# The value projection of the dilated attention, from plain fp32 operands to split parts of activations and weights

## The chip, the cores and the metric

The kernel runs as one launch on one core of a Trainium2 chip. The metric is the time of one execution on the device in microseconds (us). The profile gives one execution, recorded by the hardware profiler: the duration of single instructions on TensorE (PE; its weight loads are listed apart as PEld), VectorE (DVE), ScalarE (ACT) and GpSimd (POOL), the waits between them, the DMA transfers, and the clock granted to TensorE.

## The reference

Three transformer-like blocks over 512 tokens of width 1024 stand one behind the other. The change is in the third. Its input is normed, multiplied by one large matrix and cut up; the queries and keys of twelve heads get a norm and a partial rotation, the values get neither:

```python
h = _rmsnorm(x, g_mix[l])
proj = h @ w_in[l]
q_a, k_a, v_a, cx, cb, cc, q_m, gate_logits = jnp.split(proj, IN_SPLITS, axis=-1)
q_a = _partial_rope(_rmsnorm(q_a.reshape(b, s, ATTN_HEADS, HEAD_DIM), g_qn_attn[l]), cos, sin)
k_a = _partial_rope(_rmsnorm(k_a.reshape(b, s, ATTN_HEADS, HEAD_DIM), g_kn_attn[l]), cos, sin)
v_a = v_a.reshape(b, s, ATTN_HEADS, HEAD_DIM)
```

`v_a` is 512 tokens by 768 columns, from 1024 inputs. The attention works on interleaved subsequences (every fourth token for the second group of heads), so the kernel keeps tokens in classes: class r holds tokens r, r+4, r+8 and so on. Then come a gated convolution from `cx`, `cc` and `cb`, a cross-attention, three gated branches, an output product and a mixture of 32 experts.

## The kernel before, in words

Most products here are computed from split parts. An fp32 operand is written as a high part plus a low part, both stored as float32r, and the product is the sum of three matmuls: high by high, high by low, low by high (`split_product`, L650 to L652). ScalarE writes the high part of a weight tile (L524, 128 x 1024 elements) and GpSimd subtracts it from the weights to get the low part (L547). Two, for some products three, buffers take the parts in turn: a high part is written when the matmuls that used the same buffer before are done. `weights_ahead` on ScalarE writes the next high parts as soon as their buffers are free, but only within a run of products that are all split (`run_of`); a product that is not split ends the run.

The value projection `va` was such a product. `product_rows` computes it with the roles of the operands exchanged, so that tokens lie on the partitions of the result: the activations are the stationary operand (128 x 128), the weights the moving one (256 columns). The activations of class m are the view `by_class(PLAIN[k])[:, m, :]`: of the 512 fp32 numbers in a row, every fourth, so neighbouring columns of the stationary operand lie 16 bytes apart. There are three column chunks of 256, four token classes and eight input tiles: 96 matmuls of plain fp32, each of which TensorE runs as two instruction pairs of a weight load and a matmul. Behind each of the twelve results PE runs one step of the rotation (`rope_pe`: one 128x512 matmul at L1585, eight 64x128 at L1595), which VectorE finishes (L1603 to L1608). ScalarE copies each result out of its PSUM bank (L1830). Four banks take the results in turn.

Ahead of `va` stand the products `qa` and `ka`, six tiles each, from split parts; behind it comes a loop over 18 tiles of `cx`, `cc` and `cb` (`conv_half_pe`, L1693 to L1695), woven with 16 units of the dilated attention. The order on every engine is that of the program, and engines wait for each other by semaphores. The weights come by DMA from SyncE's queue into a ring of two slots (`load_weights`), and a slot is loaded again when its last use is past.

Of the kernel before, what the change touches and what calls it, by code (L numbers as in the profile page):

```python
# [198 lines left out]
def program(nc, a, out, phases, known):  # L199
# [3 lines left out]
    with ctx:  # L203
# [9 lines left out]
        def mark(name, key, by=1):  # L213

            s = sem(name)
            given[GROUP.get(name, name)] += by
            assert (name, key) not in marked, (name, key)
            marked[name, key] = given[GROUP.get(name, name)]
            return s, by
# [104 lines left out]
        def lin(*args, **kw):  # L324
            plan.append(Lin(*args, **kw))
# [46 lines left out]
        if "C" in phases:  # L372
            wi = a.w_in_2[0]
            lin("ck", a.w_mem_kv_2[0][:, 0:512], 512)
            lin("cv", a.w_mem_kv_2[0][:, 512:1024], 512, kind="row", rows=MT, w=256)
            lin("cq", wi[:, 4608:5120], 512, split=True)
            lin("qa", wi[:, 0:768], 768, split=True)
            lin("ka", wi[:, 768:1536], 768, split=True)
            lin("cov", None, 512, kind="attn", w=512)
            lin("va", wi[:, 1536:2304], 768, kind="row", rows=TT, w=256)  # L380
            for n, c in (("cx", 2304), ("cc", 3840), ("cb", 3072)):
                lin(n, wi[:, c:c + 768], 768, split=True, evac="act" if n == "cx" else "dve")
            for b, (w, k) in enumerate(((a.w_proj_attn_2, 256), (a.w_proj_conv_2, 768),
                                        (a.w_proj_mem_2, 512))):
                lin(f"gate{b}", wi[:, 5120 + b * D:5120 + (b + 1) * D], D, split=True)
                lin(f"proj{b}", w[0], D, k=k, w=(1024, 256, 512)[b], evac="dve", split=True)
            lin("wout2", a.w_out_2[0], D, evac="dve", split=True)
# [82 lines left out]
        for L in plan:  # L470
            run += bool(L.chunks) and not L.split
            split0[L.name] = len(split_uses)
            for n in range(len(L.chunks)):
                if not L.split:
                    chunk_uses.append(("products_done", last_use(L, n)))
                    continue
                kg, c0, ww = L.chunks[n]
                for j in range(ww // P):
                    t = c0 // P + j
                    split_uses.append((L.name, t) if kg == L.kt // L.kc - 1 else (L.name, t, kg))  # L480
                    split_from.append((chunk0[L.name] + n, L.kc, ww, j))
                    run_of.append(run)
                chunk_uses.append(("weights_split", len(split_uses) - 1))

        parts_slot, slot_before, region_free, last_in = [], [], {}, {}
        for s in range(len(split_uses)):
            two = split_uses[s][0] in ("r", "k_", "v_", "cq", "qa", "ka", "cx", "cc", "cb")
            order_ = [i for i in range(2 if two else 3)]
            i = min(order_, key=lambda i: last_in.get(i, -1))
            parts_slot.append(i)  # L490
            slot_before.append(last_in.get(i))
            last_in[i] = s
# [5 lines left out]
        def weight_parts(s):  # L498

            if parts_slot[s] == 2:  # L500
                v = third_parts.rearrange("p a (k n) -> p a k n", k=8)
            else:
                v = WP[:, 2 + parts_slot[s], :].rearrange("p (a k n) -> p a k n", a=2, k=8)
            kc = split_from[s][1]
            return v[:, 0, 0:kc], v[:, 1, 0:kc]

        def loaded_part(s):

            g, kc, ww, j = split_from[s]
            raw = Wr[:, g % RING, 0:kc * ww].rearrange("p (k n) -> p k n", k=kc)  # L510
            return raw[:, :, j * P:(j + 1) * P]

        highs = [0]
# [1289 lines left out]
        def second_act(act, prev):  # L1803
# [19 lines left out]
            for n in range(12):  # L1823
                take_head(act, 4 + n, "qa" if n < 6 else "ka", n % 6, tile(n),
                          pc("qn" if n < 6 else "kn"), turned_)
                own_step_act(act, n)
            head_root_act(act, 2)
            for j in range(12):
                ps = take_product(act, "va", j)
                nc.scalar.activation(VA[:, j % TT, (j // TT) * 256:(j // TT + 1) * 256],  # L1830
                                     ps[:, 0:256], ACT.Copy).then_inc(
                    *mark("products_read_by_act", ("va", j)))
            first_highs(act, "cx", 2)
            for i in range(len(CONV) + 1):
                if 2 <= i < NU + 2:
# [23 lines left out]
        def second_pe(pe):  # L1859
# [18 lines left out]
            def with_rope(t):  # L1878
                if t == 0:
                    head_sums_pe(pe, 15)  # L1880
                rope_pe(pe, t)

            product_rows(pe, "va", lambda k, m: by_class(PLAIN[k])[:, m, :], lambda k: [],
                         then=with_rope)
            for i in range(len(CONV)):
                if 2 <= i < NU + 2:
                    dil_turn_pe(pe, i - 2)
# [7 lines left out]
            for b in range(3):  # L1895
# [3 lines left out]
            pe.wait_ge(*at("loaded_router1", 0))  # L1899
            product(pe, "wout2", parts(0, 8), low_ready("merged"),  # L1900
                    then=lambda t: t and router_pe(pe, t - 1))

        def second_dve(dve):
            if "B" not in phases:
# [1788 lines left out]
        def _(pool):  # L3693
# [46 lines left out]
            if "C" in phases:  # L3740
# [10 lines left out]
                for n, (w, c, k) in enumerate(((a.w_router_group_2, 0, 4),  # L3751
# [4 lines left out]
                    *mark("loaded_router_bias", 0, 16))  # L3756
                pool.dma_start(BR[:, 4:36], a.b_router_expert_2.broadcast_to([P, 32])).then_inc(
                    *mark("loaded_router_bias2", 0, 16))
                for n in ("cq", "qa", "ka", "cx", "cc", "cb", "gate0", "proj0", "gate1", "proj1",
                          "gate2", "proj2", "wout2"):  # L3760
                    split_weights(pool, n)

# [142 lines left out]
```

## Time and profile before

| | us |
|---|---|
| median of three runs | 3077.6 |
| lowest, highest | 3070.44, 3086.82 |
| the profiled execution | 3072.67 |
| its span | 3070.8 |
| PE busy in the span | 2927.3 (95%) |
| DVE, ACT, POOL busy | 1352.9, 992.0, 832.1 |
| chain that ended last, share of PE | 81% |

The span goes from the first to the last recorded instruction; the execution is 1.87 us longer than its span. The page counts an engine as busy from the start of an instruction to its modelled end. Matmuls are pipelined, so the duration of one (0.39 us for 128x512) is longer than the distance to the start of the next; where PE is the bound, the distance between starts is what counts. In the timeline a row with a count x16 merges sixteen instructions, and its second column is the time from the first start to the last end.

### The profile page before, as it was taken

What the parts mean: (1) busy time and instruction counts of PE and PEld (TensorE: products, weight loads), DVE (VectorE), ACT (ScalarE), POOL (GpSimd) and SP (SyncE); (2) the same over time, 40 slices, a digit from 0 to 9 for tenths busy, and PEclk for the clock granted to TensorE, in tenths of its full rate; (3) what the DMA queues carried; (4) which work ended last, traced back from release to release, by engine and by line L of the source; (5) the groups of instructions that cost most, each with busy time, mean ns of one, the idle gap of its engine ahead of it and who ended that gap; (6) DMA issues with size and microseconds to landing.
All of it is one profiled execution on the core that took longest, in us unless ns stands there. A gap on an engine that the chain in (4) does not pass through costs nothing.

```text
span 3070.8 us, 37968 instructions
## 1 busy us (share of the span) xinstructions
PE 2927.3 (95%) x15772; PEld 2114.8 (69%) x15772; DVE 1352.9 (44%) x2277; ACT 992.0 (32%) x1599; POOL 832.1 (27%) x431
## 2 busy tenths in 40 slices
PE   8999999999997899999999998999999999999996
PEld 6687778886585786877888777787788773333332
DVE  4443230113788754143201124043522348887884
ACT  4454342333752333344423334313332320000000
POOL 3123234443231000322444322202244421211110
PEclk9999999999998999999999999999999999999998
DMA  3241222322120003321323222111133359999995
GB/s 128 95 148 59 69 83 96 96 96 81 42 86 12 2 2 104 110 69 55 104 97 99 85 97 83 55 50 58 58 97 96 145 203 419 407 396 403 409 413 217
DMA packets 207402, 416.43 MB, mean 136 GB/s; under 512 B 16358, under 2 KB 186374, under 8 KB 194304
## 3 DMA queue, kind: packets, MB, share of 16 engines
q1 hardware_dynamic: 190992, 389.05, 34.6%
q0 software_dynamic: 16096, 24.94, 2.4%
q8 instruction: 126, 2.06, 0.3%
q14 instruction: 44, 0.36, 0.0%
q10 hardware_dynamic: 144, 0.01, 0.0%
HBM read 501.70 MB, written 16.79 MB: 169 GB/s over the span
## 4 chain that ended last, share of the span: by engine, by line
PE 81%; DVE 7%; DMA 7%; ACT 3%; issue 2%; POOL 1%; SPq 0%; ACTq 0%; DVEq 0%; POOLq 0%
PE product_banks L650 14%; PE product_banks L652 14%; PE product_banks L651 14%; PE product_banks L2361 7%; PE product_banks L2391 4%; DMA A<-in_w_down 4%; PE product_banks L745 2%; PE product_banks L618 2%; DMA X<-in_w_down 1%; PE product_banks L1693 1%; PE stat_bank L877 1%; PE score_banks L1285 1%; PE product_banks L1694 1%; PE product_banks L1695 1%; PE product_banks L1306 1%
## 5 line engine op out<-in xcount | busy, mean ns | idle before, releaser
L547 POOL TENSOR_TENSOR Wr_parts<-Wr,Wr_parts 128x1024 fp32r<-128x1024 f32 (+3 forms) x223 | 524.0, 2351 | 1049.1 <-ACT Wr_parts L524 1049.0
L651 PE MATMUL product_banks<-A_parts,Wr_parts 128*128 128x512 f32 x1480 | 578.5, 391 | 0.0
L524 ACT ACTIVATE Wr_parts<-Wr 128x1024 fp32r<-128x1024 f32 (+3 forms) x223 | 228.6, 1027 | 640.5 <-PE product_banks L652 589.1
L2443 DVE STREAM_TRANSPOSE Wr<-Wr 32x128 f32<-32x128 f32 (+1 forms) x752 | 388.0, 516 | 16.3 <-DMA Wr<-token_rows,from_row 5.1
L2361 PE MATMUL product_banks<-A,Wr 128*64 128x512 f32 x1328 | 338.6, 599 | 8.4 <-DMA A<-in_w_up 7.2
L651 PEld LDWEIGHTS product_banks<-A_parts,Wr_parts 128*128 128x128 f32 x1480 | 279.6, 189 | 57.9 <-issue 1.0
L650 PE MATMUL product_banks<-H_parts,Wr_parts 128*128 128x512 f32 x744 | 296.1, 398 | 3.7 <-POOL Wr_parts L547 3.5
L650 PE MATMUL product_banks<-A_parts,Wr_parts 128*128 128x512 f32 x736 | 290.6, 395 | 6.7 <-DVE A_parts L560 4.7
L652 PE MATMUL product_banks<-H_parts,Wr_parts 128*128 128x512 f32 x744 | 290.7, 391 | 0.0
L652 PE MATMUL product_banks<-A_parts,Wr_parts 128*128 128x512 f32 x736 | 287.8, 391 | 0.0
L547 POOL TENSOR_TENSOR shared_con_parts<-Wr,shared_con_parts 128x1024 fp32r<-128x1024 f32 (+3 forms) x83 | 191.2, 2303 | 343.6 <-ACT shared_con_parts L524 343.5
L2361 PEld LDWEIGHTS product_banks<-A,Wr 128*64 128x64 f32 x1328 | 122.5, 139 | 214.2 <-issue 212.5
L651 PE MATMUL product_banks<-A_parts,shared_con_parts 128*128 128x512 f32 x592 | 231.2, 391 | 0.0
L2577 DVE SCALAR_TENSOR_TENSOR A<-product_banks,SC 128x512 f32<-128x512 f32 x64 | 44.2, 691 | 420.4 <-PE product_banks L652 404.6
L2391 PE MATMUL product_banks<-A,Wr 128*64 128x512 f32 x656 | 172.0, 599 | 15.2 <-DMA A<-in_w_down 10.2
L650 PEld LDWEIGHTS product_banks<-A_parts,Wr_parts 128*128 128x128 f32 x736 | 139.1, 189 | 41.3 <-DVE A_parts L560 7.3
L524 ACT ACTIVATE shared_con_parts<-Wr 128x1024 fp32r<-128x1024 f32 (+3 forms) x83 | 84.5, 1018 | 251.7 <-PE product_banks L652 237.3
L650 PEld LDWEIGHTS product_banks<-H_parts,Wr_parts 128*128 128x128 f32 x744 | 140.6, 189 | 34.8 <-POOL Wr_parts L547 4.3
L652 PEld LDWEIGHTS product_banks<-H_parts,Wr_parts 128*128 128x128 f32 x744 | 140.3, 189 | 29.6
L652 PEld LDWEIGHTS product_banks<-A_parts,Wr_parts 128*128 128x128 f32 x736 | 138.8, 189 | 29.3
L2391 PEld LDWEIGHTS product_banks<-A,Wr 128*64 128x64 f32 x656 | 61.3, 138 | 119.4 <-issue 117.2
L2427 ACT ACTIVATE Wr<-product_banks 128x512 f32<-128x512 f32 x48 | 26.1, 594 | 336.7 <-PE product_banks L2391 336.7
(539 smaller groups left out, 4742.0 us busy)
## 6 DMA issues: line engine op xcount, KB each, us to landing
A<-in_w_gate SPq DMA_DIRECT2D x29, 2048.0 KB, 14.1
A<-in_w_up SPq DMA_DIRECT2D x28, 2048.0 KB, 19.2
A<-in_w_down SPq DMA_DIRECT2D x28, 2048.0 KB, 21.5
Wr<-in_m_w_up SPq DMA_DIRECT2D x32, 1024.0 KB, 5.2
Wr<-in_m_w_down SPq DMA_DIRECT2D x32, 1024.0 KB, 4.8
Wr<-in_w_in SPq DMA_DIRECT2D x32, 1024.0 KB, 5.6
Wr<-in_c_w_kv SPq DMA_DIRECT2D x12, 1024.0 KB, 5.1
Wr<-in_b_w_rkv SPq DMA_DIRECT2D x12, 1024.0 KB, 4.9
```

What stands on the lines that cost most here:

```text
L524: nc.scalar.activation(weight_parts(s)[0], loaded_part(s), ACT.Copy).then_inc(*mark("weights_high", s))
L547: nc.gpsimd.tensor_tensor(lo, loaded_part(s), hi, ALU.subtract).then_inc(*mark("weights_split", s))
L618: mm = pe.matmul(bank[0:m, 0:width], w[:, k, j * P:j * P + m], rhs(kk), start=(kk == 0), stop=(kk == L.kt - 1))
L650: pe.matmul(bank[:, :], hi[:, k, :], x_hi, start=(kk == 0), stop=False)
L651: pe.matmul(bank[:, :], hi[:, k, :], x_lo, start=False, stop=False)
L652: mm = pe.matmul(bank[:, :], lo[:, k, :], x_hi, start=False, stop=(kk == L.kt - 1))
L745: mm = pe.matmul(bank[:, 0:ww], lhs(k, m), w[:, k, :], start=(k == 0), stop=(k == L.kc - 1))
L877: mm = pe.matmul(B7[:, :], ones, square(t), start=(t == 0), stop=(t == DT - 1))
L2361: mm = pe.matmul(BK[r, 0 if kind == "gate" else 1, :], XT[b % 2][:, k * P + CAP * h:k * P + CAP * h + CAP], unit_rows((kind, b, h))[:, k, ...
L2391: mm = pe.matmul(BK[r, 2 + n, :], HT[b % 2][:, k * P + CAP * h:k * P + CAP * h + CAP], unit_rows(("down", b, h))[:, k, n * T:(n + 1) * T], ...
L2443: ins = nc.vector.transpose(dst[32 * c:32 * c + 32, :].rearrange("p (k t) -> p k t", k=n)[:, :, rows], src[rows, 32 * n * c:32 * n * (c + ...
L2577: nc.vector.scalar_tensor_tensor(out=tile(40 + j % 4), in0=ps[:, :], scalar=0.0, in1=RS[:, :], op0=ALU.max, op1=ALU.mult).then_inc(*mark(" ...
```

## The change

`va` becomes a split product. Its weights go through the same two buffers as those of `qa`, `ka` and `cx`; each chunk of 256 columns is cut into two halves of four input tiles (4 x 256 = 1024 elements a part). A new function `value_rows_pe` runs over three chunks, two halves, four token classes and four input tiles, with three matmuls each: 3 x 2 x 4 x 4 x 3 = 288. The stationary operand is again the strided view of a class, now of the high and of the low parts of the activations, which exist already since `qa` and `ka` use them. All four banks are open through the two halves of a chunk. One rotation step follows every second class of a half, so there are twelve as before. On ScalarE the highs are written by `weights_ahead` and `weights_after`, and since `va` no longer ends the run of split products, those of `cx` can be written ahead too.

```diff
-            lin("va", wi[:, 1536:2304], 768, kind="row", rows=TT, w=256)
+            lin("va", wi[:, 1536:2304], 768, kind="row", rows=TT, w=256, split=True)
...
-                    split_uses.append((L.name, t) if kg == L.kt // L.kc - 1 else (L.name, t, kg))
+                    if L.kind == "row":
+                        last = (L.name, L.rows * n + L.rows - 1)
+                        split_uses.append(last if j else last + (0,))
+                    else:
+                        split_uses.append((L.name, t) if kg == L.kt // L.kc - 1 else (L.name, t, kg))
...
+            if by_name[split_uses[s][0]].kind == "row":
+                halves = WP[:, 2 + parts_slot[s], :].rearrange("p (a k n) -> p a k n", a=2, k=4)
+                return halves[:, 0], halves[:, 1]
...
+            first_highs(act, "va", 2)
             for j in range(12):
-                ps = take_product(act, "va", j)
+                if j % TT == 0:
+                    weights_ahead(act, split_uses.index(("va", j + TT - 1, 0)))
+                ps = await_product(act, "va", j)
                 nc.scalar.activation(VA[:, j % TT, (j // TT) * 256:(j // TT + 1) * 256],
                                      ps[:, 0:256], ACT.Copy).then_inc(
                     *mark("products_read_by_act", ("va", j)))
+                if j % TT == TT - 1:
+                    weights_after(act, "va", j)
...
-            product_rows(pe, "va", lambda k, m: by_class(PLAIN[k])[:, m, :], lambda k: [],
-                         then=with_rope)
+            value_rows_pe(pe, with_rope)
...
+        def value_rows_pe(pe, then):
+
+            L = by_name["va"]
+            for n in range(len(L.chunks)):
+                for part in range(2):
+                    s = split0["va"] + 2 * n + part
+                    hi, lo = weight_parts(s)
+                    pe.wait_ge(*at("weights_split", s))
+                    for m in range(TT):
+                        t = TT * n + m
+                        bank = psum_of("va", t) if part else bank_for(pe, "va", t)
+                        for k in range(4):
+                            x_hi, x_lo = (by_class(x)[:, m, :] for x in hn_parts2(4 * part + k))
+                            pe.matmul(bank[:, 0:256], x_hi, hi[:, k, :],
+                                      start=(part == 0 and k == 0), stop=False)
+                            pe.matmul(bank[:, 0:256], x_hi, lo[:, k, :], start=False, stop=False)
+                            mm = pe.matmul(bank[:, 0:256], x_lo, hi[:, k, :], start=False,
+                                           stop=(part == 1 and k == 3))
...
+                        if m % 2:
+                            then(TT * n + 2 * part + m // 2)
...
-                for n in ("cq", "qa", "ka", "cx", "cc", "cb", "gate0", "proj0", "gate1", "proj1",
+                for n in ("cq", "qa", "ka", "va", "cx", "cc", "cb", "gate0", "proj0", "gate1", "proj1",
```

PE in `va` before, from its first result to its second rotation step (L745 the value matmuls, L1430 sums for the head norms, L1585 and L1595 the rotation; a plain fp32 matmul is one row here, and x8 stands for the eight input tiles):

```order
L745 MATMUL product_banks<-Wr,A 128x256 x8
L1430 MATMUL stat_bank<-con,A 128x2 x4
L1585 MATMUL turn_bank<-A,shared_con 128x512
L1595 MATMUL score_banks<-con,small 64x128 x8
L745 MATMUL product_banks<-Wr,A 128x256 x8
L1585 MATMUL stat_bank<-A,shared_con 128x512
L1595 MATMUL score_banks<-con,small 64x128 x8
```

PE in `va` after, at its start and at the same places (L1929, L1931 and L1932 are the three matmuls of a split product; the rest is the former L1430, L1585 and L1595):

```order
L1929 MATMUL product_banks<-Wr_parts,H_parts 128x256
L1931 MATMUL product_banks<-Wr_parts,H_parts 128x256
L1932 MATMUL product_banks<-Wr_parts,A_parts 128x256
...
L1439 MATMUL stat_bank<-con,A 128x2 x4
L1594 MATMUL turn_bank<-A,shared_con 128x512
L1604 MATMUL score_banks<-con,small 64x128 x8
```

The triple at the top stands eight times ahead of each rotation step, where eight plain fp32 matmuls stood.

ACT before, from the last key tile to the start of the convolution loop (L1416 and L1418 read a key tile, L1444 is the root for the head norms, L1830 the copies of `va`, L524 a high part of weights, L1764 the exponential and its table):

```order
L1416 ACTIVATE A<-product_banks 128x512
L1418 ACTIVATE A<-product_banks,par 128x512
L1444 ACTIVATE small<-stat_bank,eps_sb 128x48
L1830 ACTIVATE A<-product_banks 128x256 x12
L524 ACTIVATE Wr_parts<-Wr 128x1024 x2
L1764 ACT_TABLE_LOAD
```

ACT after, at the same place (L533 is the former L524, L1842 the former L1830):

```order
L533 ACTIVATE Wr_parts<-Wr 128x1024
L1425 ACTIVATE A<-product_banks 128x512
L1427 ACTIVATE A<-product_banks,par 128x512
L1453 ACTIVATE small<-stat_bank,eps_sb 128x48
L533 ACTIVATE Wr_parts<-Wr 128x1024
L1842 ACTIVATE A<-product_banks 128x256 x4
L533 ACTIVATE Wr_parts<-Wr 128x1024 x2
L1842 ACTIVATE A<-product_banks 128x256 x4
L533 ACTIVATE Wr_parts<-Wr 128x1024 x2
L1842 ACTIVATE A<-product_banks 128x256 x4
L533 ACTIVATE Wr_parts<-Wr 128x1024
L1773 ACT_TABLE_LOAD
```

High parts now stand ahead of and between the copies; the second of the last pair is the first of `cx`, which stood behind all twelve copies, and only the second of `cx` is left there.

## Rows read from the trace of the kernel before

**Rows 1.** The page: span, busy time, and three of its forty-slice rows.
```profile
span 3070.8 us, 37968 instructions
PE 2927.3 (95%) x15772; PEld 2114.8 (69%) x15772; DVE 1352.9 (44%) x2277; ACT 992.0 (32%) x1599; POOL 832.1 (27%) x431
...
PEclk9999999999998999999999999999999999999998
```

**Rows 2.** Timeline of PE through `va`: start us, us, instructions, [idle <-releaser].
```profile
1992.53 4.08 PE L745 MATMUL product_banks<-Wr,A 128*128 128x256 f32 x16
...
1999.32 4.11 PE L745 MATMUL product_banks<-Wr,A 128*128 128x256 f32 x16
2003.26 1.02 PE L1585 MATMUL stat_bank<-A,shared_con 128*128 128x512 f32 x2
2004.21 1.09 PE L1595 MATMUL score_banks<-con,small 128*64 128x128 f32 x16
2005.23 4.11 PE L745 MATMUL product_banks<-Wr,A 128*128 128x256 f32 x16
...
2063.41 1.09 PE L1595 MATMUL score_banks<-con,small 128*64 128x128 f32 x16
2066.46 0.50 PE L1693 MATMUL product_banks<-H_parts,Wr_parts 128*128 128x512 f32 x1 [1.96 <-POOL Wr_parts L547]
2066.80 0.39 PE L1694 MATMUL product_banks<-A_parts,Wr_parts 128*128 128x512 f32 x1
...
2073.44 0.39 PE L1695 MATMUL product_banks<-H_parts,Wr_parts 128*128 128x512 f32 x1
2073.76 1.46 PE L1650 MATMUL product_banks<-A 64*128 64x512 f32 x5
```

**Rows 3.** Line L745: duration ns min/median/max, first and last start us.
```profile
L745 PEld LDWEIGHTS product_banks<-Wr,A x320: 190/329/333, 1240.8 to 2062.0; 128*128 128x128 f32 x160
...
L745 PEld LDWEIGHTS product_banks<-Wr,H x64: 190/190/190, 173.8 to 187.4; 128*128 128x128 f32 x64
L745 PE MATMUL product_banks<-Wr,H x64: 379/379/379, 174.0 to 187.6; 128*128 128x256 f32 x64
```

**Rows 4.** Windows (us, busy of PE, PEld, DVE, ACT, POOL, clock, DMA): `va`'s first result; L2213.
```profile
1992.50:1996.40 3.90, 3.90 (x18) 3.90 (x18) 0.00 (x0) 0.59 (x2) 0.00 (x0) 1.00 0.01 4
2504.40:2511.80 7.40, 7.40 (x32) 7.40 (x32) 3.46 (x14) 0.00 (x0) 4.65 (x5) 1.00 0.69 268
```

**Rows 5.** Line L2213, stationary operand in steps of eight numbers.
```profile
L2213 PEld LDWEIGHTS stat_bank<-SC,Wr x32: 334/336/336, 2511.8 to 2519.2; 128*128 128x128 f32 x32
L2213 PE MATMUL stat_bank<-SC,Wr x32: 401/402/403, 2511.9 to 2519.3; 128*128 128x128 f32 x32
```

**Rows 6.** PE's groups by form, 1970 to 1976.8 us, a tile of `ka`.
```profile
L650 PEld LDWEIGHTS product_banks<-H_parts,Wr_parts 128*128 128x128 f32 x8 | 1.5, 188 | 0.5 <-issue 0.2
```

**Rows 7.** Timeline of PE: the last tile of `ka`, and a stretch behind a wait.
```profile
1958.64 1.84 PE L1430 MATMUL stat_bank<-con,A 128*128 128x2 f32 x8 [4.00 <-ACT small L1444]
...
1961.66 0.63 PE L651 MATMUL product_banks<-A_parts,Wr_parts 128*128 128x512 f32 x1
1962.08 0.63 PE L652 MATMUL product_banks<-H_parts,Wr_parts 128*128 128x512 f32 x1
...
1986.46 0.40 PE L651 MATMUL product_banks<-A_parts,Wr_parts 128*128 128x512 f32 x1
...
1991.49 0.39 PE L652 MATMUL product_banks<-H_parts,Wr_parts 128*128 128x512 f32 x1
1991.72 0.95 PE L1430 MATMUL stat_bank<-con,A 128*128 128x2 f32 x8
```

**Rows 8.** Timelines of ACT, POOL and DVE beside the end of `ka` and of `va`.
```profile
1983.82 0.60 ACT L1416 ACTIVATE A<-product_banks 128x512 f32<-128x512 f32 x1 [4.08 <-PE product_banks L652]
...
2062.94 1.99 ACT L524 ACTIVATE Wr_parts<-Wr 128x1024 fp32r<-128x1024 f32 x2
...
2064.06 5.12 POOL L547 TENSOR_TENSOR Wr_parts<-Wr,Wr_parts 128x1024 fp32r<-128x1024 f32 x2 [83.40 <-ACT Wr_parts L524]
...
2058.21 0.68 DVE L1605 TENSOR_TENSOR A<-A 128x512 f32<-128x512 f32 x1
2064.12 2.83 DVE L1605 TENSOR_TENSOR A<-A 128x512 f32<-128x512 f32 x1
```

**Rows 9.** Windows of PE behind `va` (us, busy of PE, clock, DMA).
```profile
2080.00:2230.00 150.00, 150.00 (x762) 1.00 0.19 57
2230.00:2420.00 190.00, 189.02 (x835) 1.00 0.30 94
```

**Rows 10.** SyncE's waits, 2330 to 2600 us.
```profile
SPq L2281 <- PE product_banks L652: 37.8, 1, 37.8
```

More of the change, by code:

```diff
@@ L486, in program @@
         for s in range(len(split_uses)):
-            two = split_uses[s][0] in ("r", "k_", "v_", "cq", "qa", "ka", "cx", "cc", "cb")
+            two = split_uses[s][0] in ("r", "k_", "v_", "cq", "qa", "ka", "va", "cx", "cc", "cb")
             order_ = [i for i in range(2 if two else 3)]
@@ L510, in loaded_part @@
             raw = Wr[:, g % RING, 0:kc * ww].rearrange("p (k n) -> p k n", k=kc)
+            if by_name[split_uses[s][0]].kind == "row":
+                return raw[:, 4 * j:4 * j + 4, :]
             return raw[:, :, j * P:(j + 1) * P]
@@ L1901, in second_pe @@
                     then=lambda t: t and router_pe(pe, t - 1))
+        def value_rows_pe(pe, then):
[15 more added lines that the diff above has]
+                                           stop=(part == 1 and k == 3))
+                        if part:
+                            mm.then_inc(*mark("products_done", ("va", t)))
+                        elif m == TT - 1:
+                            mm.then_inc(*mark("products_done", ("va", t, 0)))
+                        if m % 2:
+                            then(TT * n + 2 * part + m // 2)
         def second_dve(dve):
```

## The prediction, on record before the changed kernel ran

> **What bounds the kernel now.** I read the page first: PE is busy for 2927.3 of 3070.8 us at nearly full clock [rows 1]. So what counts is the distance between the starts on PE, and a step on another engine matters only where PE waits for it. Then I read the timeline of PE through the value projection. Sixteen instructions of L745 (a result's eight matmuls, two instructions each) start at 1999.32 and the rotation behind them at 2003.26: 3.94 us, or 0.246 us each. A rotation step takes 0.95 and 1.02 us, and PE never waits until the last value is done. The stage is 12 results with 12 rotation steps; behind it PE waits 1.96 us for POOL's low part of `cx` [rows 2].
>
> Why 0.246 us, though? The same line also runs with contiguous operands in the first block. There the 64 starts lie between 174.0 and 187.6 us, 0.216 us apart, and a weight load takes 190 ns. In `va` it takes 329 ns [rows 3], and in the window of its first result PEld is busy for the whole 3.90 us, as PE is [rows 4]. PE merely seems to compute there: it waits for its stationary operand. A second place settles whether streaming or loading is the bound. L2213 moves only 128 columns, half as many, with a stationary operand in steps of eight numbers. Its load takes 335 ns, its starts are 7.4 us/31 = 0.239 us apart [rows 5], and PEld is again busy throughout [rows 4]. Half the columns bring almost nothing. A strided load of 128 columns thus holds PE for 0.239 to 0.246 us, whatever streams beside it. A contiguous one holds it for about 0.10 us: eight of L1430, which stream two columns each, go from 1991.72 to 1992.53 [rows 2, 7].
>
> The Trainium skill says in "SBUF — State Buffer", section "Door 1: The DMA port swizzle", that reads within one 16-byte line run at full bandwidth and that "each access that crosses to a new line pays a penalty". A view with every fourth fp32 number crosses a line at each column, and the trace agrees: 0.246 us against about 0.10. The rule speaks against this change, since the parts are read in the same steps.
>
> **Part 1, the matmuls.** Removed are 96 plain fp32 matmuls, 192 load-and-matmul pairs: 192 x 0.246 = 47.2 us. Added are 288 float32r matmuls of 256 columns. In the split products that the trace has, each matmul has its own load, also where two in a row use the same high part (L650 and L651 each have one), so I count 288 loads. No row shows a strided float32r load, nor a float32r matmul of 256 columns. Bounds for one:
> - Streaming: 22 steps of 512 columns go from 1986.46 to 1991.49, 0.229 us each [rows 7], so 256 columns are estimated at 0.114 us.
> - Loading, if the steps cost a float32r load nothing: 188 ns, as long as a contiguous fp32 one [rows 3, 6], so about 0.10 us of PE. Streaming is then the bound: 0.114 us, 32.8 us in all, a gain of 14.4.
> - Loading, if the steps cost the same as before: 0.239 to 0.246 us, 68.8 to 70.8 us in all, a loss of 21.6 to 23.6.
> - If 256 float32r columns streamed as slowly as plain fp32: 2 x 0.216 = 0.432 us, 124.4 us, a loss of 77.2.
>
> I take 0.246. Contiguous loads last equally long for both types, both are four bytes wide, and the view steps by the same 16 bytes as L745's. That makes **+23.6 us**. All of it lies on the chain: each group between two rotation steps grows from 3.94 us to 24 x 0.246 = 5.90 us, and nothing but PE's own work stands there.
>
> The skill's "TensorE: Matmul & The Clock Gate", section "LDWEIGHTS (loading the stationary operand)", gives the load as columns divided by 1.2 GHz, 107 ns for 128 columns, with no term for the step. The contiguous rows agree with it, the strided ones don't. By it this part would be the gain of the second bound, which is the first rival below.
>
> **Part 2, the wait behind `va`.** The first high part of `cx` no longer stands behind the last copy on ACT. It waits for the first half of the last chunk, so ACT and POOL have four classes of matmuls and two rotation steps, 4 x 12 x 0.246 + 2 x 1.97 = 15.8 us, for about 1.0 and 2.4 us. The wait of 1.96 us goes. With it goes what follows it: the first tile of `cx` takes 2066.46 to 2073.76 = 7.30 us, its first matmuls at the lower of the two clock levels, against 24 x 0.229 = 5.50 us: 1.8 us [rows 2, 7]. Together **-3.8 us**. What is late next is the second part of `cx`: 3.5 us behind the last value against 2.0 us of rotation and 5.5 us of the first tile, so nothing. If the wait stayed after all, the result would be 3.8 us higher; I see no larger gain here.
>
> **Part 3, splitting `va`'s weights.** Six highs on ACT (1.0 us) and six lows on POOL (2.4 to 2.6 us) [rows 8], POOL being idle for 83.40 us there. The first high can start when the fifth tile of `ka` is done, at 1983.8 us, and its low ends by 1987.4, 5 us ahead of need (`va` starts at 1992.53). Each later one has a half, 15.8 us, for 3.5 us. So nothing; without that cover each would cost up to 3.5 us, six of them 21. Queued behind the first high on ACT are the reads of the key tile (L1416, L1418), 1.0 us late; PE takes their squares at 1991.72 at the earliest, over 6 us behind. VectorE's rotation slows where POOL works beside it, 2.83 instead of 0.68 us [rows 8], but PE waits for the rotation two steps back, about 16 us. Nothing. The 12 copies, 12 rotation steps and the transfers are the same in number. A ring slot is released at the split instead of the product, which is earlier. Nothing, and no loss from the open banks: the first bank of a chunk was copied a whole three classes before.
>
> **Sum.** 23.6 - 3.8 = **+19.8 us**, on the profiled execution (3072.67): 3092.5. That execution lies 4.9 us below the median of 3077.6, from which it would be 3097.4; I say 3095. Does the shift reach the end? Behind the stage PE is busy for 150.00 of 150 and 189.02 of 190 us [rows 9], and the prefetch for the experts waits for PE itself, 37.8 us at a stretch [rows 10]. So it is carried whole.
>
> **Rivals.**
> 1. *The steps cost float32r loads nothing (faster).* The place is the load in `value_rows_pe`; the price is 0.114 us each: 32.8 - 47.2 - 3.8 = -18.2 us, 3057 between the two bases. It decides below the spacing at which 288 of them take 51.0 us, 0.177. For it: plain fp32 runs in two instructions, and its load may do something a float32r load doesn't. Against: equal durations when contiguous, and L2213. 0.11.
> 2. *In between*, 0.12 to 0.23 us a load: -16 to +15 us. No row speaks for such a number. 0.04.
> 3. *The clock falls.* Streaming fills only 0.114 of 0.246 us. At the lower clock a 512-column matmul takes 0.42 us [rows 7]; rotation would double, +23 us, and if loads doubled too another +71: 3118 to 3189. Against: L2213 streams 0.108 of 0.239 us and its clock is 1.00 [rows 4]. 0.03.
> 4. *256 float32r columns stream as plain fp32*: +73 us, 3168. The trace has only 512-wide ones. 0.02.
>
> The forecast has 0.80. Its own range is 3088 to 3104, from the spacing (0.239 to 0.250), a wait of 3.8 us that stays, and the two bases. The range for 8 in 10 adds a little of rival 2 and some spread between runs: 3078 to 3108. What a measurement can tell from no change is about 0.5%, 15.4 us, and the forecast is only 4.4 us beyond it. Of its 0.80 I put 0.16 within; with rival 2 that makes 0.20 for no change, 0.11 for faster, and 0.69 for slower.
>
> **What would show it.** Right: PEld of L1929, L1931 and L1932 at about 330 ns and PEld busy all the time; 5.9 us between rotation steps; the stage about 95 us long instead of 72; no wait at the first matmul of `cx`, and its tile in 5.5 us; clock at the higher level. Wrong: loads of 190 ns and 2.7 us between rotation steps (rival 1), waits on POOL's low parts inside `va` (part 3), a lower granted clock there (rival 3), or matmuls over 0.25 us apart with PEld idle (rival 4).

## The result, and the profile after

| | before | after |
|---|---|---|
| median of the runs, us | 3072.78 (19 runs) | 3090.89 (19 runs) |
| lowest to highest | 3066.26 to 3086.82 | 3082.99 to 3094.84 |
| span of the profiled execution | 3070.8 | 3089.6 |
| ratio after to before | | 1.0051, 95% interval 1.0042 to 1.0061 |

The changed kernel is slower by 0.51%; by the medians it is 18.1 us, by the two profiled spans 18.8. The page of the changed kernel:

```profile
span 3089.6 us, 38176 instructions
PE 2947.7 (95%) x15868; PEld 2133.8 (69%) x15868; DVE 1361.0 (44%) x2277; ACT 998.1 (32%) x1605; POOL 846.0 (27%) x437
```

PE has 96 instructions more (288 for 192) and is busy 20.4 us longer; PE's and PEld's shares stay the same [rows 1]. The timeline of PE through `va`, as in [rows 2] (start us, us, instructions; L1702 and L1659 are the former L1693 and L1650):

```profile
2000.91 0.51 PE L1929 MATMUL product_banks<-Wr_parts,H_parts 128*128 128x256 f32 x1
2001.26 0.40 PE L1931 MATMUL product_banks<-Wr_parts,H_parts 128*128 128x256 f32 x1
2001.50 0.39 PE L1932 MATMUL product_banks<-Wr_parts,A_parts 128*128 128x256 f32 x1
...
2006.62 1.02 PE L1594 MATMUL stat_bank<-A,shared_con 128*128 128x512 f32 x2
2007.57 1.09 PE L1604 MATMUL score_banks<-con,small 128*64 128x128 f32 x16
...
2078.12 0.40 PE L1931 MATMUL product_banks<-Wr_parts,H_parts 128*128 128x256 f32 x1
...
2083.26 0.39 PE L1932 MATMUL product_banks<-Wr_parts,A_parts 128*128 128x256 f32 x1
2083.49 1.02 PE L1594 MATMUL stat_bank<-A,shared_con 128*128 128x512 f32 x2
2084.44 1.09 PE L1604 MATMUL score_banks<-con,small 128*64 128x128 f32 x16
2085.46 0.50 PE L1702 MATMUL product_banks<-H_parts,Wr_parts 128*128 128x512 f32 x1
...
2091.15 1.57 PE L1659 MATMUL product_banks<-A 64*128 64x512 f32 x6
```

Between two rotation steps there were 3.94 us and are now 2000.91 to 2006.62 = 5.71 us. In the last group 22 steps go from 2078.12 to 2083.26, 0.2336 us each. No idle time stands at the first matmul of `cx` (2085.46), and its first tile takes 5.69 us where it took 7.30. The loads of line L1929 (duration ns min/median/max), and the window of a whole group (busy of PE, PEld, DVE, ACT, POOL, clock, DMA), as in [rows 3, 4]:

```profile
L1929 PEld LDWEIGHTS product_banks<-Wr_parts,H_parts x96: 307/330/330, 1992.3 to 2082.7; 128*128 128x128 f32 x96
...
2000.98:2006.60 5.62, 5.62 (x24) 5.62 (x25) 1.69 (x3) 0.00 (x0) 0.00 (x0) 1.00 0.00 0
2098.00:2248.00 150.00, 150.00 (x762) 112.94 (x761) 67.13 (x165) 47.93 (x84) 40.82 (x18) 1.00 0.20 58
2248.00:2438.00 190.00, 189.02 (x834) 156.21 (x833) 42.00 (x48) 58.71 (x86) 86.10 (x45) 1.00 0.29 93
```

A strided float32r load lasts 330 ns, as the plain fp32 one did, and PEld is busy through the whole group. PE itself is busy for 93.06 of the stage's 93.06 us. Behind the stage PE is as full as before [rows 9], so the loss is carried on. Where the 18.8 us between the spans lie:

| stretch, us | before | after | difference |
|---|---|---|---|
| first value matmul to first of `cx` | 73.93 (1992.53 to 2066.46) | 93.1 (1992.4 to 2085.46) | +19.2 |
| first tile of `cx` | 7.30 | 5.69 | -1.6 |
| from there to the first L2213 (2504.2; 2521.9, L2251 there) | 430.4 | 430.8 | +0.3 |
| from there to the end | 566.6 | 567.7 | +1.1 |

The remaining -0.2 us lies ahead of the stage and in rounding.

Steps within a group have to be told from the step behind a rotation. In the kernel before, the group that [rows 2] shows as x16 from 1999.32 is, seen from its second instruction on:

```profile
1999.76 3.66 PE L745 MATMUL product_banks<-Wr,A 128*128 128x256 f32 x15
```

The first step takes 1999.32 to 1999.76 = 0.44 us. The other fifteen go from 1999.76 to the rotation at 2003.26, 0.233 us each. That is what a step costs in the changed kernel too (0.2336), whose first step takes 0.35 us (2000.91 to 2001.26). The 0.246 us of the prediction is the average of one long step and fifteen short ones.

### The profile page after: what moved, and what is told of

The parts are those of the page before. It is cut to its first block, busy times and chain, and to the rows that moved or that the text cites. A ratio compares the mean times of both kernels' runs of the same rounds, so it can differ in the third digit from the quotient of the medians.

```text
span 3089.6 us, 38176 instructions
## 1 busy us (share of the span) xinstructions
PE 2947.7 (95%) x15868; PEld 2133.8 (69%) x15868; DVE 1361.0 (44%) x2277; ACT 998.1 (32%) x1605; POOL 846.0 (27%) x437
## 4 chain that ended last, share of the span: by engine, by line
PE 81%; DVE 7%; DMA 7%; ACT 3%; issue 2%; POOL 1%; SPq 0%; ACTq 0%; DVEq 0%; POOLq 0%
PE product_banks L659 14%; PE product_banks L661 14%; PE product_banks L660 14%; PE product_banks L2399 7%; PE product_banks L2429 4%; DMA A<-in_w_down 4%; PE product_banks L627 2%; DMA X<-in_w_down 1%; PE product_banks L1702 1%; PE stat_bank L886 1%; PE score_banks L1294 1%; PE product_banks L1703 1%; PE product_banks L1704 1%; PE product_banks L1315 1%; PE product_banks L754 1%
## 5 line engine op out<-in xcount | busy, mean ns | idle before, releaser
L556 POOL TENSOR_TENSOR Wr_parts<-Wr,Wr_parts 128x1024 fp32r<-128x1024 f32 (+3 forms) x229 | 537.8, 2350 | 1051.5 <-ACT Wr_parts L533 1051.5
L533 ACT ACTIVATE Wr_parts<-Wr 128x1024 fp32r<-128x1024 f32 (+3 forms) x229 | 235.0, 1028 | 684.5 <-PE product_banks L661 597.4
L2429 PE MATMUL product_banks<-A,Wr 128*64 128x512 f32 x656 | 173.5, 601 | 19.2 <-DMA A<-in_w_down 12.7
L533 ACT ACTIVATE shared_con_parts<-Wr 128x1024 fp32r<-128x1024 f32 (+3 forms) x83 | 84.5, 1018 | 252.6 <-PE product_banks L661 238.1
```

The costliest lines, as they stand in the source:

```text
L533: nc.scalar.activation(weight_parts(s)[0], loaded_part(s), ACT.Copy).then_inc(*mark("weights_high", s))
L556: nc.gpsimd.tensor_tensor(lo, loaded_part(s), hi, ALU.subtract).then_inc(*mark("weights_split", s))
L2429: mm = pe.matmul(BK[r, 2 + n, :], HT[b % 2][:, k * P + CAP * h:k * P + CAP * h + CAP], unit_rows(("down", b, h))[:, k, n * T:(n + 1) * T], ...
```

## The experiments

Two theories stood against each other. The first: what a value matmul costs is its weight load, and the load costs what it does because of the step of its read. The second: a float32r matmul of 256 columns costs 0.234 us by itself, or one behind another with the same operand does. The changed kernel cannot tell them apart, since all its value matmuls have both.

### Contiguous reads, in the changed kernel

```diff
-                            x_hi, x_lo = (by_class(x)[:, m, :] for x in hn_parts2(4 * part + k))
+                            x_hi, x_lo = (x[:, m * P:(m + 1) * P] for x in hn_parts2(4 * part + k))
```

> The changed kernel with the stationary operand of the value matmuls read contiguously (tokens m*128 to m*128+127 instead of class m); the class order of the values is left out. Theory (the step of the stationary read is what each matmul pays, 0.234 us): weight loads fall from 330 to about 190 ns, matmuls start 0.114 us apart, the 288 take 33 instead of 67 us, and the time falls by 34 us against the changed kernel, to 18 us under the kernel before. Rival (256 float32r columns, or a float32r matmul after a float32r matmul with the same high part, cost 0.234 us whatever the load does): spacing and time stay as in the changed kernel, +18 us.

Measured, a group of the timeline, the loads of L1929 and the window of a group:

```profile
2011.94 0.28 PE L1931 MATMUL product_banks<-Wr_parts,H_parts 128*128 128x256 f32 x1
...
2013.50 0.28 PE L1932 MATMUL product_banks<-Wr_parts,A_parts 128*128 128x256 f32 x1
2013.62 1.02 PE L1594 MATMUL stat_bank<-A,shared_con 128*128 128x512 f32 x2
...
L1929 PEld LDWEIGHTS product_banks<-Wr_parts,H_parts x96: 186/192/192, 2004.8 to 2062.6; 128*128 128x128 f32 x96
...
2010.60:2013.50 2.90, 2.90 (x27) 2.86 (x24) 1.79 (x3) 0.00 (x0) 0.00 (x0) 1.00 0.69 233
```

Thirteen steps in 1.56 us are 0.120 us each, loads last 192 ns, and the stage takes 60.2 us (2004.8 to 2065.0) instead of 93.1. That is 32.9 us less, where 34 were expected; the second theory is out. In the window (columns as above) PEld is busy for 2.86 of 2.90 us here too, since loads of 192 ns that start every 0.120 us overlap. That PEld is busy throughout does not show that loads are the bound; the distance between starts does, set against that of contiguous reads.

The time of the whole, though, was 3071.95 us, 0.9993 of the kernel before (0.998 to 1.0007), and not 18 us less. Two things stand in the profiled execution (3076.29 us). The stage starts 12 us later than in the two before (of that in the last section). And the values are others: from the first L2213 at 2499.8 us to the end of the span (3074.5) it takes 574.7 us instead of 566.6. PE runs 2320 instructions there in both. That the router sends tokens to other experts, and that this costs the 8 us, is likely but not shown. That the values matter is: the six kernels that compute everything take 565.2 to 568.0 us for this stretch, and those that leave part of `va` out 562.1 to 574.7. So only the stage is read where part is left out.

### Contiguous reads, in the kernel before

```diff
-            product_rows(pe, "va", lambda k, m: by_class(PLAIN[k])[:, m, :], lambda k: [],
+            product_rows(pe, "va", lambda k, m: PLAIN[k][:, m * P:(m + 1) * P], lambda k: [],
```

> The kernel before with the stationary operand of its plain fp32 value matmuls read contiguously; the class order of the values is left out. Theory: streaming becomes the bound, 0.216 instead of 0.246 us for each of 192, so 5.8 us less than before. So the same edit is worth 34 us with 288 loads that stream 0.114 us, and 6 us with 192 that stream 0.216. Rival (the step costs each load a fixed extra 0.13 us on top of its streaming): 25 us less.

Measured:

```profile
1998.92 3.72 PE L745 MATMUL product_banks<-Wr,A 128*128 128x256 f32 x16
2002.48 1.02 PE L1585 MATMUL stat_bank<-A,shared_con 128*128 128x512 f32 x2
```

3.56 us/16 = 0.2225 us, and the stage takes 69.3 us (1992.5 to 2061.8) instead of 73.9: 4.6 us less, where 5.8 were expected. From its second instruction on the group takes 0.216 us a step (1999.24 to 2002.48 for fifteen), so 0.017 us less than with strided reads (0.233), and the first step takes 0.32 instead of 0.44. The expectation had set 0.216, a price without first steps, against 0.246, an average with them. The fixed price on top of streaming is out. One edit is worth 33 us in one kernel and 5 in the other: the load only counts by what it exceeds the streaming. The whole is 3080.23 us, 1.0034 of the kernel before (1.0024 to 1.0045). The last stretch takes 572.9 us, 6.3 more; with the 4.6 less of the stage that makes +1.7 of the +9.1 us between the medians. The profiled execution, 3072.9 us, was the shortest of eight; what the others have more is not shown.

### Steps of two and of three numbers

```diff
+                            x_hi, x_lo = (x.rearrange("p (i r) -> p r i", r=2)[:, m % 2, (m // 2) * P:(m // 2 + 1) * P]
+                                          for x in hn_parts2(4 * part + k))
...
+                            x_hi, x_lo = (x[:, m:m + 3 * P:3] for x in hn_parts2(4 * part + k))
```

> The changed kernel with the stationary operand read in steps of two numbers (8 bytes) instead of four; the class order of the values is left out. Theory A (the cost comes with each new 16-byte line): two numbers of a line are used, so half the lines are crossed and the load costs no more, or little more, than a contiguous one: spacing 0.114 to 0.13 us. Theory B (any step costs the full price): 0.234 us as with four.

> The changed kernel with the stationary operand read in steps of three numbers (12 bytes); the class order of the values is left out. Theory A (price by lines touched): 96 lines for 128 numbers, three quarters of what steps of four touch, so about 0.175 to 0.18 us if the price is in proportion. Theory B (any step costs the full price): 0.234 us. If two and three both give 0.114, only steps of a whole line cost.

Each ran once (3075.84 and 3072.19 us). Measured with two:

```profile
L1930 PEld LDWEIGHTS product_banks<-Wr_parts,H_parts x96: 193/195/201, 2004.7 to 2062.7; 128*128 128x128 f32 x96
...
2011.76 0.28 PE L1930 MATMUL product_banks<-Wr_parts,H_parts 128*128 128x256 f32 x1
...
2012.72 0.28 PE L1933 MATMUL product_banks<-Wr_parts,A_parts 128*128 128x256 f32 x1
```

and with three:

```profile
L1929 PEld LDWEIGHTS product_banks<-Wr_parts,H_parts x96: 251/261/265, 1989.9 to 2063.8; 128*128 128x128 f32 x96
...
1997.69 0.34 PE L1929 MATMUL product_banks<-Wr_parts,H_parts 128*128 128x256 f32 x1
...
2000.89 0.34 PE L1929 MATMUL product_banks<-Wr_parts,H_parts 128*128 128x256 f32 x1
```

Steps of two give 0.96/8 = 0.120 us, the same as contiguous; steps of three 3.20/18 = 0.178 us; steps of four 0.2336. (In the groups of the first two classes steps of three give 0.174: 22 go from 1990.19 to 1994.01.) Theory A holds as it was put. Counted in pieces of 16 bytes that a load of 128 numbers touches, these are 64, 96 and 128, and a piece costs 1.81 to 1.85 ns in steps of three (0.174/96, 0.178/96) and 1.83 in steps of four (0.2336/128). For 64 that makes an estimate of 0.117 us, just below the 0.120 that contiguous reads take as well. The proportion ends there: a contiguous load touches 32 pieces, 0.059 us by it, and L1430, which streams only two columns, has steps of 0.10 us [rows 2, 7]. What sets the 0.120 us of the contiguous form is open: its columns by themselves are estimated at 0.114 (half of 0.229, [rows 7]). Steps of eight, one number to every second piece, cost hardly more than four: L2213 had 0.239 us [rows 5]. The Trainium skill's "SBUF — State Buffer", section "Door 1: The DMA port swizzle", asks for at least two accesses to a 16-byte line for full bandwidth; the step of two, which has two, agrees with it at 0.120 us.

### Half of the streaming

```diff
-                            pe.matmul(bank[:, 0:256], x_hi, hi[:, k, :],
+                            pe.matmul(bank[:, 0:128], x_hi, hi[:, k, 0:128],
```

(the same in the other two matmuls, and in the plain fp32 one of the kernel before)

> The changed kernel with only the first 128 of the 256 weight columns streamed in each value matmul (half of the values is left out and filled with copies of the other half); the 288 strided loads stay. Theory (the load is the bound): matmuls stay 0.234 us apart, the stage stays at 93 us. Rival (load and streaming share the time): 0.18 us apart, the stage 15 us shorter.

Each of the two ran once (3111.48 us, and 3067.83 for the kernel before). Measured in the changed kernel:

```profile
1996.76 0.42 PE L1930 MATMUL product_banks<-Wr_parts,H_parts 128*128 128x128 f32 x1
...
1999.59 0.44 PE L1930 MATMUL product_banks<-Wr_parts,H_parts 128*128 128x128 f32 x1
...
2002.16 0.44 PE L1933 MATMUL product_banks<-Wr_parts,A_parts 128*128 128x128 f32 x1
2002.39 1.81 PE L1439 MATMUL stat_bank<-con,A 128*128 128x2 f32 x8
2004.06 2.05 PE L1594 MATMUL turn_bank<-A,shared_con 128*128 128x512 f32 x2
2006.05 1.98 PE L1604 MATMUL score_banks<-con,small 128*64 128x128 f32 x16
...
1997.00:2110.00 113.00, 113.00 (x500) 91.79 (x502) 35.61 (x46) 13.74 (x35) 14.80 (x7) 0.63 0.10 29
```

The distance is (2002.16 - 1999.59)/11 = 0.2336 us, exactly that of 256 columns: the load is the bound. But the stage is not 93 but 114.7 us long (1996.8 to 2111.5), and the theory's second number missed. In the last row the granted clock averages 0.63 over it: with half the columns the clock was at its lower level for most of the stage, where it was 1.00 throughout with 256. Outside the stage it is 0.98 in this execution as in that of the kernel before. The rotation then takes 1.99 and 1.90 us instead of 0.95 and 1.02. The strided loads don't take longer at the lower level, 0.234 us at either. This is rival 3 of the prediction, in another kernel than the one it was put for.

> The kernel before with only 128 of the 256 weight columns streamed in each plain fp32 value matmul (half of the values is left out). This is for the 0.246 us there against 0.234 in the changed kernel. If a strided load has one price, 0.234, and the missing 0.012 us come from the two passes of streaming beside it (0.216 us of 0.246), the spacing falls to 0.234 to 0.239 us. If a plain fp32 load is itself dearer than a float32r load, it stays at 0.246.

Measured in the kernel before with half its columns:

```profile
1998.82 4.00 PE L746 MATMUL product_banks<-Wr,A 128*128 128x128 f32 x16
2002.66 1.02 PE L1586 MATMUL stat_bank<-A,shared_con 128*128 128x512 f32 x2
...
1999.16 3.66 PE L746 MATMUL product_banks<-Wr,A 128*128 128x128 f32 x15
...
1992.14:2065.40 73.26, 70.70 (x419) 59.48 (x418) 33.31 (x48) 9.27 (x29) 2.94 (x2) 1.00 0.14 42
```

3.84/16 = 0.240 us, just above the 0.234 to 0.239 that was expected if strided loads have one price. The third row, the same group from its second instruction on, shows why it is not less: the first step takes 1998.82 to 1999.16 = 0.34 us and the other fifteen 0.233 each (1999.16 to 2002.66). Within a group a load in steps of four costs 0.233 us in both kernels, plain fp32 or float32r, with 128 columns or 256. Only the first step behind a rotation changes with what is streamed: 0.44 us with 256 plain fp32 columns, 0.34 with 128, 0.35 with 256 float32r columns. Why is open. In the last row, the whole stage, the clock is 1.00: here half the columns did not bring it down.

### Part 2 of the change alone, and the change without it

```diff
                 # the kernel before, in the loop over the value copies
-            first_highs(act, "cx", 2)
+                if j == 9:
+                    first_highs(act, "cx", 2)
```

> The kernel before with one edit, the first two high parts of cx written behind the tenth of the twelve value copies instead of behind the last. That is part 2 of the change alone. Theory: the wait of 1.96 us ahead of cx goes, and with it the stretch at the lower clock, 1.8 us: 3.8 us less than before. Rival (the clock falls there anyway, or the time is lost again behind): 2.0 us less or nothing.

Measured:

```profile
2075.40 1.09 PE L1595 MATMUL score_banks<-con,small 128*64 128x128 f32 x16
2076.42 0.50 PE L1693 MATMUL product_banks<-H_parts,Wr_parts 128*128 128x512 f32 x1
...
2082.09 1.57 PE L1650 MATMUL product_banks<-A 64*128 64x512 f32 x6
```

The wait is gone and the first tile takes 5.67 us: 2.0 + 1.6 = 3.6 us, as expected, and the rival of 2.0 us or nothing is out. The whole is 3067.15 us against 3071.11, ratio 0.9986 (0.9976 to 0.9997).

The changed kernel without this part asks for no high part of `cx` before the last copy:

```diff
-                if j % TT == 0:
+                if j in (0, 4):
                     weights_ahead(act, split_uses.index(("va", j + TT - 1, 0)))
...
-                if j % TT == TT - 1:
+                if j in (3, 7):
                     weights_after(act, "va", j)
```

> The changed kernel with the high parts of cx written behind the last value copy, as in the kernel before, so without part 2 of the change. Theory: PE waits about 2 us for POOL ahead of cx again, and the first tile of cx takes 7.3 instead of 5.7 us if the clock falls behind that wait: 3.5 to 4 us more than the changed kernel. Rival: the slower streaming of this stage lets the clock fall elsewhere or not at all, and only the 2 us come back.

Measured:

```profile
2084.99 0.79 PE L1702 MATMUL product_banks<-H_parts,Wr_parts 128*128 128x512 f32 x1 [1.96 <-POOL Wr_parts L556]
2085.58 0.63 PE L1703 MATMUL product_banks<-A_parts,Wr_parts 128*128 128x512 f32 x1
...
2092.23 1.57 PE L1659 MATMUL product_banks<-A 64*128 64x512 f32 x6
```

The 1.96 us are back, and the tile takes 7.24 us: 3.5 us together. In the whole it can't be told from the changed kernel: 1.0064 (1.0043 to 1.0085) of the kernel before, against 1.0051 (1.0042 to 1.0061).

### Fewer strided loads

```diff
-                            pe.matmul(bank[:, 0:256], x_hi, hi[:, k, :],
+                            pe.matmul(bank[:, :].rearrange("p (a n) -> p a n", a=2), x_hi, both_[:, :, k, :],
                                       start=(part == 0 and k == 0), stop=False)
-                            pe.matmul(bank[:, 0:256], x_hi, lo[:, k, :], start=False, stop=False)
...
+                link(dve, nc.vector.tensor_copy(v, ps[:, 0:256]))
+                nc.vector.tensor_tensor(v, ps[:, 256:512], v, ALU.add).then_inc(
+                    *mark("products_read_by_dve", ("va", j)))
```

> The changed kernel with its first two matmuls joined: one load of the strided high part of the activations, and 512 columns (256 of high and 256 of low weights) streamed past it into the two halves of a bank; the two halves are added by VectorE instead of copied by ScalarE. Everything is computed. 192 loads instead of 288. Theory (one strided load costs 0.234 us, streaming hides under it as long as it is shorter): 96 x 0.234 + 96 x 0.234 = 45 us instead of 67, so 22 us less than the changed kernel and 4 us less than the kernel before. Rival (what counts is columns streamed, 768 a triple, at a rate given by the step): no change against the changed kernel.

Measured:

```profile
2002.62 0.51 PE L1926 MATMUL product_banks<-Wr_parts,H_parts 128*128 128x512 f32 x1
2002.97 0.28 PE L1928 MATMUL product_banks<-Wr_parts,A_parts 128*128 128x256 f32 x1
2003.09 0.51 PE L1926 MATMUL product_banks<-Wr_parts,H_parts 128*128 128x512 f32 x1
```

A pair takes 0.47 us, two loads of 0.235, although 768 columns stream past them as before. The stage takes 71.0 us (1993.9 to 2065.0), 22.1 less than the changed kernel, as expected, so its price does not go by columns streamed. The whole is 3067.36 us against 3070.92, 0.9985 (0.9971 to 0.9999): this form is a little faster than the kernel before, and at no measurable distance from part 2 alone (0.9986).

### Parts copied into class order

```diff
+        CLASS_HI = [high(n) for n in (21, 22, 23, 40, 41, 42, 43, 48)]
+        CLASS_LO = [high(n) for n in (18, 19, 20, 49, 54, 55, 32, 33)]
...
+            pe.wait_ge(*at("classes_ready", 0))
...
-                            x_hi, x_lo = (by_class(x)[:, m, :] for x in hn_parts2(4 * part + k))
+                            x_hi, x_lo = (x[:, m * P:(m + 1) * P] for x in (CLASS_HI[4 * part + k], CLASS_LO[4 * part + k]))
...
+            dve.wait_ge(*at("probs_turned", ("c", 2, 1)))
+            for k in range(DT):
+                for src, dst in zip(hn_parts2(k), (CLASS_HI[k], CLASS_LO[k])):
+                    ins = nc.vector.tensor_copy(class_order(dst), by_class(src))
+            ins.then_inc(*mark("classes_ready", 0))
```

> The changed kernel with the high and low parts of the activations copied once into class order by VectorE (16 copies of 128x512, some 11 to 14 us) while it is idle beside the products of ka, into tiles that are free by then; the value matmuls then read contiguously. Everything is computed. Theory: matmuls 0.114 us apart, 34 us less than the changed kernel and 18 us less than the kernel before (ratio 0.994). The copies are hidden, since VectorE is idle from 1959 to 1997 us. Rival: the copies read in steps too and cost more than the gap holds, and PE waits for them; less is won by as much as they are late.

Measured, in VectorE's timeline, PE's timeline and the window of the stage:

```profile
1973.31 0.64 DVE L1971 CAST A_parts<-H_parts 128x512 fp32r<-128x512 f32 x1 [2.49 <-PE turn_bank L1497]
...
1981.31 0.66 DVE L1971 CAST A_parts<-A_parts 128x512 fp32r<-128x512 f32 x1
...
2010.16 0.38 PE L1932 MATMUL product_banks<-Wr_parts,A_parts 128*128 128x256 f32 x1
...
2013.13 1.02 PE L1596 MATMUL stat_bank<-A,shared_con 128*128 128x512 f32 x2
...
2004.30:2064.50 60.20, 60.20 (x514) 49.07 (x513) 41.04 (x47) 12.95 (x23) 14.72 (x7) 1.00 0.18 54
```

The 16 copies take 8.7 us, from 1973.31 to 1981.97, and are done 22 us before the first value matmul at 2004.3. The rival is out. A group takes 2.97 us, the stage 60.2. The whole is 3055.79 us against 3071.11 of the kernel before in the same comparison, ratio 0.9948 (0.9934 to 0.9962). It computes everything and beats both kernels: it is faster than the kernel before by 0.52%, where the change as made is slower by 0.51%. The medians are 15.3 us apart where 18 were expected: the stage is 13.7 us shorter (73.93 against 60.2). A matmul takes 0.120 us and not 0.114, and the first of a group more.

## Why the prediction was right

**The forecast and its size.** +19.8 us was forecast, +18.1 measured (medians) and +18.8 (spans); the time, 3090.89 us, lies in the range. Over 19 runs the median of the kernel before came out 4.8 us lower than the three runs had shown. I had moved the sum half-way to the median of those three, and that makes 2.5 of the 4.1 us by which the 3095 named is too high; the sum on the profiled execution, 3092.5, was nearer. That +19.8 comes within 1 us of the +18.8 of the spans is in part luck: part 1 was 2.3 us too large, and 1.1 us at the end belong to no step.

**Part 1, the matmuls.** The mechanism was right: a strided float32r load costs what a strided plain fp32 load costs, and the matmuls wait for it. The contiguous, the stepped, the joined and the halved kernel each show it on another side. I had leaned on PEld being busy throughout, which is no sign by itself: it is so with contiguous reads too, at half the distance. Half the columns of L2213, and the 0.216 us of the contiguous L745, were the sound part of the argument.

The term for the 288 matmuls was too large: 70.8 us, and 12 x 5.71 = 68.5 were measured, so +21.3 against 47.2 us instead of +23.6. The step that missed is the unit price. I divided a whole group of 16 by 16 and had 0.246 us, in which the long first step behind the rotation is spread over the group; within a group it was 0.233 us already in the kernel before. Multiplied by 24 instead of 16, the first step's excess was counted one and a half times a group, while it comes once and is smaller in the changed kernel (0.35 us in place of 0.44): 0.35 + 23 x 0.2336 = 5.72 us, where I had 5.90. The 0.239 of L2213, the lower end I had kept, was nearer.

**Part 2, the wait.** -3.8 was forecast. The two profiles show -2.0 and -1.6, and the same 3.5 to 3.6 come out when the part is made or undone alone. Right, in place and in size.

**Part 3, the cover.** No wait of PE on a low part stands anywhere in the stage: PE is busy for all of its 93.06 us. Right.

**The shift is carried to the end.** +17.4 us stand at the end of the first tile of `cx`, +17.6 at the first L2213, and the last stretch adds 1.1 us that no step named. The six kernels that compute everything run the same code there and take 565.2 to 568.0 us for it, so 1.1 us is within their scatter.

**The rivals.** Rival 1 did not come up: strided loads take 330 ns. It took 0.114 us for a contiguous 256-column float32r matmul; it is 0.120, which makes the stage 60.2 us, as the contiguous kernel shows. Rival 2, 0.12 to 0.23 us a load, did not come up with steps of four; steps of three lie in it, at 0.174 to 0.178. Rival 3 did not come up either, the clock stayed at 1.00. In the changed kernel with 128 columns it did, at +21.6 us for the stage (93.1 to 114.7), near the 23 it had for the doubled rotation; its further term for doubled loads was wrong, since the loads did not double. Rival 4 is out with 0.120.

## What to carry to other kernels

Where a matmul's stationary operand is a strided view, compare the distance between starts with that of the same matmul on a contiguous operand, or see whether it stays when half the columns are streamed. If the load is the bound, count loads and not columns, and a form with cheaper matmuls but more of them loses. Splitting fp32 into three float32r products is such a form, with 3 loads for 2. The busy share of the weight loads alone doesn't tell, since it was full at 0.234 us and nearly so at 0.120. Take the price from within a group, and count the longer step at a group's start once. Where the load is the bound, either bring the operand into order once on an idle engine (8.7 us of VectorE here, which shortened TensorE's stage by 32.9 us against the change as made), or stream more columns past each load.

## What the runs showed of the hardware that I had not expected

- A load's price follows the 16-byte pieces it touches: with steps of one or two fp32 numbers a 256-column matmul takes 0.120 us alike, with three 0.174 to 0.178, with four 0.234, and eight cost 0.239 with 128 columns.
- A load in steps of four costs the same 0.233 us for plain fp32 as for float32r within a group; only the first step behind the rotation differs (0.44 and 0.35 us).
- A strided load takes the same 0.234 us whether TensorE is granted its upper or its lower level, while the rotation behind it takes about twice the time.
- Streaming half as many columns made the changed kernel's stage 21.6 us longer, because the granted clock fell to 0.63 on average. Less work for the same load-bound distance can cost more. It need not: the kernel before kept a clock of 1.00 with half its columns, at the same distance of 0.233 us. What tells the two apart is open.
- Executions differ ahead of the stage, whatever stands in it: its first matmul starts between 1989.9 and 2004.8 us in the twelve profiles. The windows 950 to 1060 us (busy of PE, clock, DMA) of the kernel before and of the copying kernel:

```profile
950.00:1060.00 110.00, 90.66 (x1292) 0.88 0.01 2
```

```profile
950.00:1060.00 110.00, 91.53 (x1101) 0.77 0.01 1
```

The same code ran there, at an average clock of 0.88 in one and 0.77 in the other, and did fewer instructions (1101 for 1292) in that time. The four profiles with 0.77 (contiguous, steps of two, part 2 alone, copies) are those whose stage starts at 2004.3 us or later; the other eight have 0.83 to 0.91. What sets the clock there is open. Stages of single executions were therefore compared from their own first instruction, and whole times only by their medians.
